# First feed-forward: the down product as seven block products instead of eight

**Profiler page.** The page is one execution under the profiler, slowest core; times in us unless marked ns, Lnnn a source line. Parts: engine busy times, 40 slices in busy tenths (PEclk is TensorE's granted clock), DMA queues, the critical chain, the costliest instruction groups (busy, mean ns, idle before and its releaser), DMA issues.

```text
span 2790.6 us, 32012 instructions
## 1 busy us (share of the span) xinstructions
PE 2728.8 (98%) x12499; PEld 2211.9 (79%) x12499; DVE 1754.9 (63%) x2235; ACT 1122.7 (40%) x1582; POOL 642.3 (23%) x548
## 2 busy tenths in 40 slices
PE   9999999999999999999999999999999999999997
PEld 6877667788888788888878888766777888888886
DVE  6776554589999853233324444576547787776567
ACT  4322543343333443221235565665345322223543
POOL 1213111001101053011002222113423244444013
PEclk9999999999999999999999999999999999999999
DMA  3215532334444474334622233566543365657773
GB/s 123 78 67 157 132 94 91 139 99 136 116 122 129 140 248 144 121 136 150 226 91 88 72 102 93 168 187 187 196 167 125 134 215 186 204 191 244 267 249 128
DMA packets 147285, 414.49 MB, mean 149 GB/s; under 512 B 18616, under 2 KB 23352, under 8 KB 147136
## 3 DMA queue, kind: packets, MB, share of 16 engines
q1 hardware_dynamic: 115024, 309.97, 34.3%
q0 software_dynamic: 32112, 102.48, 12.0%
HBM read 309.46 MB, written 102.92 MB: 148 GB/s over the span
## 4 chain that ended last, share of the span: by engine, by line
PE 82%; DVE 9%; ACT 4%; issue 2%; DMA 2%; POOL 1%; SPq 0%; DVEq 0%; POOLq 0%; ACTq 0%
PE ps L218 80%; DVE cacc L189 1%; ACT PB L183 1%; PE ps L221 1%; POOL ga L186 1%; DVE PB L189 1%; DVE cv L189 1%; DVE tl L186 0%; DVE YA L186 0%; DMA raw<-in_w_win 0%; DVE AL L189 0%; DVE stk L186 0%; DVE sqacc L186 0%; DVE wl L186 0%; ACT gt L183 0%
## 5 line engine op out<-in xcount | busy, mean ns | idle before, releaser
L218 PE MATMUL ps<-AH,wh 128*128 128x512 f32 (+1 forms) x1104 | 446.5, 404 | 19.1 <-DVE T L186 5.7
L218 PE MATMUL ps<-AH,wl 128*128 128x512 f32 (+1 forms) x1104 | 432.2, 391 | 0.0
L218 PE MATMUL ps<-AL,wh 128*128 128x512 f32 (+1 forms) x1104 | 431.6, 391 | 0.0
L218 PEld LDWEIGHTS ps<-AH,wh 128*128 128x128 f32 (+1 forms) x1104 | 206.6, 187 | 73.5 <-issue 13.1
L218 PE MATMUL ps<-stk,stk 128*128 128x512 f32 (+3 forms) x832 | 242.2, 406 | 11.9 <-DVE small L198 5.9
L218 PEld LDWEIGHTS ps<-AH,wl 128*128 128x128 f32 (+1 forms) x1104 | 206.5, 187 | 46.5
L218 PEld LDWEIGHTS ps<-AL,wh 128*128 128x128 f32 (+1 forms) x1104 | 207.0, 188 | 44.5 <-issue 2.9
L218 PEld LDWEIGHTS ps<-stk,stk 128*128 128x128 f32 x832 | 146.7, 190 | 80.1 <-issue 32.6
L186 DVE TENSOR_TENSOR wl<-raw,wh 128x1024 fp32r<-128x1024 f32 (+1 forms) x76 | 112.7, 1484 | 150.9 <-ACT wh L183 135.8
L218 PE MATMUL ps<-euh,ewt 128*128 128x512 f32 x640 | 197.9, 389 | 1.3 <-DVE eul L186 1.3
L186 POOL TENSOR_TENSOR wl<-raw,wh 128x1024 fp32r<-128x1024 f32 (+3 forms) x47 | 102.5, 2181 | 324.4 <-ACT wh L183 324.3
(11 more groups left out here) (321 smaller groups left out, 6395.0 us busy)
## 6 DMA issues: line engine op xcount, KB each, us to landing
ewr<-in_dn SPq DMA_DIRECT2D x88, 256.0 KB, 3.1
pwr<-in_w_up SPq DMA_DIRECT2D x38, 512.0 KB, 4.2
swr<-in_w_gu SPq DMA_DIRECT2D x38, 512.0 KB, 4.3
raw<-in_w_w2in SPq DMA_DIRECT2D x32, 512.0 KB, 4.2
scr_u<-cv SPq DMA_DIRECT2D x22, 512.0 KB, 2.6
eur<-scr_u SPq DMA_DIRECT2D x44, 256.0 KB, 3.2
scr_u<-uu SPq DMA_DIRECT2D x22, 512.0 KB, 9.6
alr<-in_dn POOLq DMA_DIRECT2D x11, 1024.0 KB, 10.3
```

The lines of the kernel that those rows point to most:

```text
L218: return Issued(self, self.e.matmul(out, l, r, start=start, stop=stop, skip_group_check=onto))
```

**Starting point.**

- time, median of 3: 2790.98 us (2790.71 to 2793.44)
- profiled execution: its time, its span: 2792.19 us, 2790.6 us
- TensorE (PE) busy: 98% of the span, 12499 matmuls
- VectorE (DVE) busy: 63%
- ScalarE (ACT) busy: 40%
- GpSimd (POOL) busy: 23%
- mean DMA rate: 149 GB/s
- first feed-forward, 19 pairs: about 600 to 958 us
- first feed-forward, down product: 958.8 to 1192.6 us

**Reference program.**

```python
h2 = rms_norm(x, norm2_g[l])
up = h2 @ w_up[l]                                   # 1024 x 5632
up = causal_depthwise_conv(up, ffn_dw_w[l])
gate, val = jnp.split(up, 2, axis=-1)
x = x + (jax.nn.silu(gate) * val) @ w_down[l]       # 2816 -> 1024
```

**Change tried.** The down product becomes seven block products of 11 steps (77 steps of 12 matmuls), by the table `DOWN` of the second feed-forward. Four of its operands are sums of weight blocks and four are sums of gated blocks. GpSimd makes them during the pairs, four sums of 128x512 in each pair, in one SBUF tile of 1 MB (`TW1`): a DMA loads four blocks, four operations work in place, a DMA stores the result to DRAM. Alternate pairs take weight blocks and gated blocks; the last three rounds (gated blocks 9, weights 10, gated blocks 10) come behind the pairs. The down product reads its operands from there or from the original places. The even-numbered products accumulate in one set of four banks, which is read out after each of them (`INTO1`, `onto`). ScalarE and VectorE now make all high and low halves there. GpSimd no longer makes low halves. In the projection behind it the first two tiles and the row norm use other PSUM banks.

```diff
-        homes = [("g", k, 0, 1) for k in range(4)] + [("a", 6, 1, 5), ("a", 7, 1, 5), ("g", 4, 1, 5), ("g", 5, 1, 5)]
-        homes += [("a", 4, 1, 7), ("a", 5, 1, 7), ("g", 4, 0, 2), ("g", 5, 0, 2)]
-        homes += [("g", k, 1, 7) for k in range(4)] + [("a", k, 1, 7) for k in range(4)]
+        homes = [("g", k, 0, 1) for k in range(4)] + [("g", 4, 0, 2), ("g", 5, 0, 2), ("g", 4, 1, 5), ("g", 5, 1, 5)]
+        homes += [("a", k, 1, 7) for k in (0, 1, 2)] + [("a", 6, 1, 7), ("a", 7, 1, 7)]
+        homes += [("a", k, 1, 7) for k in (4, 5, 3)] + [("g", k, 1, 7) for k in range(4)]
...
+        for x in range(2):
+            one = Area(nc, sq + 4096 * x, sq + 4096 * x + 4096)
+            self.EUR.append(Area(nc, one.lo + 2048, one.hi).get("eur", [P, 512])[:, :])
+            self.EU.append(tuple(one.get("eu", [P, 512], F32R)[:, :] for _ in range(2)))
+            self.EU_FREE.append(7)
+        self.TW1 = Area(nc, sq, sq + 8192).get("tw1", [P, 4, 512])
...
-    E_FREE = {slot: max(w for w in range(88) if w % DW == slot) for slot in range(DW)}
+    INTO1 = [((0, 1),), ((0, 0), (4, 0)), ((0, 0),), ((0, 0),), ((4, 0),), ((0, 1),), ((4, 1),)]
+    E_SLOT = [w % DW for w in range(74)] + [6, 7, 8]
+    E_FREE = {slot: max(w for w in range(77) if w < 74 and w % DW == slot or w == 68 + slot > 73) for slot in range(DW)}
...
+    def e_freed(self, q, p):
+        q.wait_ge(self.S.fe1, (4, 12, 16, 20, 24)[p])
...
-        for w in range(88):
-            p, k = w // 22, w % 22
+        for w in range(7 * NK):
+            p, k = w // NK, w % NK
             q.wait_ge(S.dwl1, w + 1)
-            q.wait_ge(S.dul1, 22 * (p // 2) + k + 1)
-            if k == 0:
-                q.wait_ge(S.fe1, 4 * (p - 1))
-            wh, wl = self.EWT[w % DW]
-            uh, ul = self.EU[k]
+            q.wait_ge(S.dul1, w + 1)
+            if k == 0 and p > 1:
+                self.e_freed(q, p - 2)
+            wh, wl = self.EWT[self.E_SLOT[w]]
+            uh, ul = self.EU[w % 22]
+            first, onto = k == 0 and p in (0, 1, 3, 5), p in (2, 4, 6)
             for n in range(4):
                 if w == 0:
                     q.wait_ge(S.snp1, NQ)
                     q.wait_ge(S.ev1, 7 * NQ - 6 if n < 3 else 7 * NQ)
                 out, ws = self.d_bank(p, n), slice(n * P, n * P + P)
-                q.mm(out, wh[:, ws], uh, k == 0, False)
-                q.mm(out, wh[:, ws], ul, False, False)
-                t = q.mm(out, wl[:, ws], uh, False, k == 21)
-                if k == 21:
+                q.mm(out, wh[:, ws], uh, first, False, onto)
+                q.mm(out, wh[:, ws], ul, False, False, onto)
+                t = q.mm(out, wl[:, ws], uh, False, k == NK - 1, onto)
+                if k == NK - 1:
                     t.then_inc(S.dn1)
-            if k < 21:
+            if k < NK - 1:
                 t.then_inc(S.dk1)
...
         def evacuate(p, j):
-            n, c = 4 * (p % 2) + j, HALF[p // 2]
             q.wait_ge(S.dn1, 4 * p + j + 1)
             q.wait_ge(S.dxr, 128)
-            q.tt(self.XR[:, n, c], self.XR[:, n, c], self.d_bank(p, j), ALU.subtract).then_inc(S.fe1)
+            for n, half in self.INTO1[p]:
+                x = self.XR[:, n + j, HALF[half]]
+                q.tt(x, x, self.d_bank(p, j), ALU.subtract).then_inc(S.fe1)
...
-        for w in range(88):
-            if w >= 6:
-                d_low(w)
-            if 6 <= w < 10:
-                u_low(w)
-            for p in range(3):
-                if 0 <= w - 22 * (p + 1) - 7 < 4:
-                    evacuate(p, w - 22 * (p + 1) - 7)
-                if p < 2 and 0 <= w - 22 * (p + 1) - 10 < 4:
-                    into(0, 4 * p + w - 22 * (p + 1) - 10)
+        for w in range(6, 7 * NK):
+            d_low(w)
+            u_low(w)
+            for p in range(5):
+                if 0 <= w - NK * (p + 1) - 7 < 4:
+                    evacuate(p, w - NK * (p + 1) - 7)
+                if p > 2 and 0 <= w - NK * (p + 1) - 10 < 4:
+                    into(0, 4 * (p - 3) + w - NK * (p + 1) - 10)
+            if 71 <= w < 75:
+                evacuate(5, w - 71)
         for n in range(4):
...
-        def u_low(u):
-            h, l = self.EU[u % 22]
-            q.wait_ge(S.duh1, u + 1)
-            q.tt(l, self.EUR[u % 22], f32(h), ALU.subtract).then_inc(S.dul1)
-
...
+        def weight_sums(j):
+            q.wait_ge(S.tl1, 4)
+            q.wait_ge(S.jd1, 32 * j)
+            q.dma(self.TW1[:, :, :], self.io["dn1"][2 * j:2 * j + 2, :, :, :].rearrange("i h p c -> p (i h) c")).then_inc(
+                S.jl1, 16)
+            a11, a21, a12, a22 = [self.TW1[:, x, :] for x in range(4)]
+            q.wait_ge(S.jl1, 48 * j + 16)
+            q.tt(a22, a21, a22, ALU.add).then_inc(S.jb1)
+            q.wait_ge(S.jb1, 8 * j + 1)
+            q.tt(a21, a11, a21, ALU.subtract).then_inc(S.jb1)
+            q.wait_ge(S.jb1, 8 * j + 2)
+            q.tt(a11, a22, a11, ALU.subtract).then_inc(S.jb1)
+            q.wait_ge(S.jb1, 8 * j + 3)
+            q.tt(a12, a12, a11, ALU.subtract).then_inc(S.jb1)
+            q.wait_ge(S.jb1, 8 * j + 4)
+            q.dma(self.io["s_s1"][j, :, :, :], self.TW1[:, :, :]).then_inc(S.jd1, 16)
+
+        def block_sums(j):
+            q.wait_ge(S.jd1, 32 * j + 16)
+            q.wait_ge(S.du1, 32 * j + 32)
+            for x in range(2):
+                q.dma(self.TW1[:, 2 * x:2 * x + 2, :], self.io["s_u1"][2 * j + x, :, :].rearrange("p (h t) -> p h t", t=512)).then_inc(
+                    S.jl1, 16)
+            b12, b11, b22, b21 = [self.TW1[:, x, :] for x in range(4)]
+            q.wait_ge(S.jl1, 48 * j + 48)
+            q.tt(b11, b12, b11, ALU.subtract).then_inc(S.jb1)
+            q.wait_ge(S.jb1, 8 * j + 5)
+            q.tt(b12, b22, b12, ALU.subtract).then_inc(S.jb1)
+            q.wait_ge(S.jb1, 8 * j + 6)
+            q.tt(b22, b22, b11, ALU.subtract).then_inc(S.jb1)
+            q.wait_ge(S.jb1, 8 * j + 7)
+            q.tt(b21, b21, b22, ALU.subtract).then_inc(S.jb1)
+            q.wait_ge(S.jb1, 8 * j + 8)
+            q.dma(self.io["s_t1"][j, :, :, :], self.TW1[:, :, :]).then_inc(S.jd1, 16)
+
         for n in range(NQ):
             added(n)
-        q.wait_ge(S.dul1, 10)
-        for u in range(10, 22):
-            u_low(u)
-        for n in range(1, 4):
-            summed(0, n)
-        for u in range(22, 44):
-            u_low(u)
-        for n in range(4, 8):
+            if n % 2:
+                block_sums(n // 2)
+            else:
+                weight_sums(n // 2)
+        block_sums(9)
+        weight_sums(10)
+        block_sums(10)
+        for n in range(1, 8):
             summed(0, n)
...
-                self.e_done(q, w - DW)
-            q.dma(self.EWR[w % DW], self.io["dn1"][w % 22, w // 22 % 2, :, :]).then_inc(sem, 16)
+                self.e_done(q, w - DW if w < 74 else w - 5)
+            kind, *at = self.DOWN[w // NK][0]
+            k = w % NK
+            if kind == "s":
+                q.wait_ge(S.jd1, 32 * k + 16)
+                src = self.io["s_s1"][k, :, at[0], :]
+            else:
+                src = self.io["dn1"][2 * k + at[0], at[1], :, :]
+            q.dma(self.EWR[self.E_SLOT[w]], src).then_inc(sem, 16)
 
         def u_load(u):
             sem, v = self.eu_sem(u)
-            t, k = u // 22, u % 22
+            kind, *at = self.DOWN[u // NK][1]
+            k = u % NK
             q.wait_ge(S.duh1, u - 3)
-            q.wait_ge(S.du1, 16 * (k + 1))
             if u >= 22:
-                self.e_done(q, 22 + k)
+                self.e_done(q, u - 22)
             else:
                 q.wait_ge(S.tl1, 4)
-                q.wait_ge(S.prd1, 7 * (NQ - 1) + self.EU_FREE[k])
-            q.dma(self.EUR[k], self.io["s_u1"][k, :, HALF[t]]).then_inc(sem, 16)
+                q.wait_ge(S.prd1, 7 * (NQ - 1) + self.EU_FREE[u])
+            if u in (20, 21):
+                q.wait_ge(S.jd1, 32 * NK)
+            if kind == "t":
+                q.wait_ge(S.jd1, 32 * k + 32)
+                src = self.io["s_t1"][k, :, at[0], :]
+            else:
+                q.wait_ge(S.du1, 16 * (2 * k + at[0] + 1))
+                src = self.io["s_u1"][2 * k + at[0], :, HALF[at[1]]]
+            q.dma(self.EUR[u % 22], src).then_inc(sem, 16)
...
-        for w in range(9, 88):
+        for w in range(9, 7 * NK):
             d_load(w)
-            if w < 21:
+            if w < 7 * NK - 1:
                 u_load(w + 1)
             if 12 <= w < 20:
                 q.wait_ge(S.prd1, 7 * NQ)
                 q.dma(self.XR[:, w - 12, :], self.io["s_x1"][w - 12, :, :]).then_inc(S.dxr, 16)
-            if 29 <= w < 51:
-                u_load(w - 7)
```

(69 more changed lines are left out.)

**After the run.** Slower: a run takes 1.8% more time than it did.

| | before | after |
|---|---|---|
| median | 2791.57 us (4 runs) | 2842.22 us (2838.53 to 2843.86, 4 runs) |
| ratio | | 1.0179, 95% interval 1.0163 to 1.0195 |
| profiled span | 2790.6 us | 2839.8 us |
| matmuls | 12499 | 12367 |
| first pair's first matmul | 588.0 us | 587.6 us |

A forecast was written before the change was run, and what follows sets the result against it. TensorE was taken to bound both stages, with GpSimd's turn slightly longer than a pair. 2791.0 us less 29.8 for matmuls plus 21 of stall gave 2782 us, range 2762 to 2812.

The forecast's parts named there:

- TensorE bounds both stages: Pairs and down product: a matmul each 0.226 us without idle time; 132 fewer in the down product save 29.8 us.
- VectorE's taking over the low parts of the gated tiles: Down product: costs nothing, as VectorE is busy only 35.9 of 110 us there.
- A GpSimd sum costs VectorE 0.2 to 0.3 us: Pairs: delay estimated from the second feed-forward, 14 us for some 64 sums; 0.9 to 1.2 us a pair.
- VectorE's free time of 0.8 us a pair: Pairs: VectorE busy 95.8 of 100 us; the delay about fills the free time, costing 0 to 8 us in all.
- GpSimd's turn of store, accumulating loads, load and sums: Pairs: the tighter limit, 20.2 us a turn against 19.0 a pair, 21 us of stall with VectorE's delay hidden inside.
- 1.2 us a pair: Pairs: predicted stall from GpSimd's turn, times 18 is 21 us.
- the last block sums just fit: Down product: the last block sums must land by its step 20, 54 us in, which just fits.
- the prediction's sum: Whole kernel: 2791.0 - 29.8 + 21 = 2782 us.
- The way named for a slower end: Pairs: load 2 us longer behind accumulating loads, turn 22 us, 54 us lost, kernel 2815 us; slower overall given 0.30.

**Why the prediction was wrong.**

The kernel took 2842.2 us where 2782 were predicted, with a range of 2762 to 2812, and it got slower where faster was the likelier call.

**The main cause.** In the 19 pairs GpSimd's sums read SBUF while VectorE, already 96% busy, works on operands that both lie in SBUF, and the two delay each other. VectorE's time per pair rose from 18.2 to 21.3 us, the pair from 19.0 to 21.6. Over the 18 pairs behind the first that is about 47 us, more than the 29.8 that one block product less saves. Shown by: the low parts of 128x1024 at 1635 ns instead of 1217; with all sums left out and every transfer kept they took 1216 ns, the pairs 19.0 us and the kernel 2781.6 us (2792.7 before, on the same chip); with the sums kept and the transfers left out the pairs took 22.0 us and the kernel 2839.7 us; with fills, which only write SBUF, in place of the sums the low parts took 1217 ns.

**TensorE bounds both stages, and 132 matmuls or 29.8 us go.** Right: the matmul count fell by 132 and the down product runs at the old rate of 443 in 100 us. Only 21.5 us of it arrived. The other 8 went in the down product's first steps, where VectorE came late with the low parts and TensorE, after a wait of 5.4 us, ran its next matmuls at a lower granted clock (0.74 over the first 22.6 us). So VectorE's taking over the low parts of the gated tiles, put at nothing because VectorE has room on average, was not quite free: the room wasn't there at the start.

**A GpSimd sum costs VectorE 0.2 to 0.3 us, so the contention about fits VectorE's free time of 0.8 us a pair and hides in GpSimd's turn.** This step failed. The price measured 0.8 us a sum with four in a pair and 0.9 with two. I had read it in the second feed-forward's pairs, where four sums a pair were already running and the delay, averaged, was small. (With the weight sums there, which I had left out, it is 19 us for 64 sums, 0.3 us each.) There VectorE is 77 to 83% busy, and GpSimd's rounds fall partly on its waits and on operations that read PSUM, which aren't delayed. Worked out from the two traces, GpSimd's sums lay over VectorE operations with two SBUF inputs for 49% of their time there, and for 88% in the new pairs. That is a factor of 1.8 in overlap for one of 2.7 in price, so it explains the direction and most of the size; no run varied VectorE's load. An average from a stage with slack was carried into a stage without.

**GpSimd's turn of store, accumulating loads, load and sums is 20.2 us, more than a pair.** The size was nearly right, by an estimate for the two accumulating loads that was not worked out from rows. With the sums replaced by fills that read nothing from SBUF, VectorE ran undisturbed, and the turn alone set the pair at 20.7 us (kernel 2817.2 us). But these fills were as long as the delayed sums, 7.4 us for four, where undisturbed sums take 5.4: without the contention the turn would be about 18.7 us, an estimate, and would fit. And in the real change the turn is the second limit, with 0.8 us to spare in each pair; VectorE's delayed work is the first. The prediction took the larger of the two bounds, as it should, and had the wrong one on top: 1.2 us a pair instead of 2.6.

**The rest of the kernel is untouched, and the last block sums just fit.** The last sums did fit: their store was issued 40 us into the down product, and TensorE never waited for it. But the prediction's sum had no term for the ends of the stage. TensorE waited 13.5 us at the second pair, because the accumulating loads stood in GpSimd's queue behind its first round, and 6.5 us before the down product, whose first weight load stood behind a store that waited for the late VectorE. With the accumulating loads issued first the 13.5 us went, the down product, now 18.6 us longer, took them back, and the kernel took 2837.3 us. Behind the down product the kernel lost 3.9 us more. No run was made for that, but all five variants that were run kept 3 to 6 us of it, the one without sums too, so the sums aren't its cause. The way named for a slower end, a turn of 22 us through the queue and 2815 us, had neither the right cause nor the full size.

The losses of the two profiled runs add up to 47 + 13.5 + 6.5 + 8 + 4 = 79 us, less 29.8 for the matmuls: 49 us, as the spans show.

What stays open is how much of the first wait and of the late start of the down product could be had back without moving the loss elsewhere. Even without any sum the kernel kept a wait of 5.9 us at the second pair and a down product 9 us above its matmuls' time.

**What to carry to other kernels.**

Before work is moved to GpSimd, look at what VectorE does in that very stage: with VectorE 96% busy, for the most part on two SBUF operands, each 128x512 sum on GpSimd cost it 0.8 to 0.9 us, where a stage with slack showed 0.2 to 0.3. Work out each engine's time per period on its own, with the delay that it would suffer there, and compare all of them with the period: without the delay of VectorE, but with a turn of GpSimd as long as before, the pair only fell from 21.6 to 20.7 us, and it took leaving out GpSimd's operations altogether to see 19.0. And a queue that gets new work in order needs its first and last round checked against what stands behind them: here that cost 13.5 us at one end, or about as much at the other.

**What the runs showed of the hardware.**

- A GpSimd operation that only writes SBUF delayed VectorE by nothing: with 59 fills of 128x2048 in 300 us the low parts kept 1217 ns. With 56 sums of 128x512, which read, they took 1654 ns where the transfers were left out, and 1635 with them. The same page of the Trainium skill, "SBUF — State Buffer", section "Who interferes with whom", makes this distinction between reading and writing; the runs agree with it.
- The delay isn't bound to one kind of VectorE operation. With the transfers left out the sums fell on the convolution taps (SCALAR_TENSOR_TENSOR, two SBUF tensors), and these went from a mean of 1281 to 1825 ns, while the weight sums stayed at 688; in the full change they fell on the weight sums, which went from 691 to 1178, and the taps took 1298. The phase decides who pays, and the total per sum stays about the same, 0.9 and 0.8 us.
- GpSimd pays as well. Its sum of 128x512 took 1271 ns at the shortest, 1888 on average in the full change and 2104 with the transfers left out.
- Short waits cost TensorE clock as well. In the pairs after, with a wait of about 2 us in each pair, its mean granted clock was 0.97: 276.39 us of busy time for 1167 matmuls is 0.237 us each, where 300.00 us for 1326 is 0.226. How much of the kernel's time this cost was not separated, as VectorE set the pair. Straight after the wait of 13.5 us a matmul had 0.79 us instead of 0.39, in a stretch (620 to 640 us) with a granted clock of 0.84, a mix of its levels of 1.2 and 2.4 GHz. The Trainium skill, page "TensorE: Matmul & The Clock Gate", section "What's actually happening", says that the throttled state is the default and activity releases it; these rows agree.
